# First three weight tiles issued from ScalarE's DMA queue instead of SyncE's

## The diff under test

SyncE's stream leaves out both halves of w0, and w1 and w2. ScalarE issues the first half of w0 behind `vecs`, and the second half, w1 and w2 behind its `warm` activation, ahead of its first split. Buffers, semaphores' targets and the order of the splits stay as they were.

```diff
 LOADS = [("w", 0), ("x", 0)] + [_l for _l in FIRST_SPLITS if _l[0] not in ("w0", "x0")] + [("w", _t) for _t in range(FIRST, N_TILES)]
-STREAM = FIRST_SPLITS + [("w", _t) for _t in range(FIRST, N_TILES)]
+
+BY_ACT = [("w0", 0), ("w0", 1), ("w", 1), ("w", 2)]
+STREAM = [_l for _l in FIRST_SPLITS if _l not in BY_ACT] + [("w", _t) for _t in range(FIRST, N_TILES)]
...
                 if kind == "x0":
                     sp.dma_start(part(raw[RAW_PLACE["x", 0][0]], t), part(x_t[:, 0, :], t)).then_inc(x0_loaded[t], 16)
                     continue
-                if kind == "w0":
-                    sp.dma_start(halved(raw[raw_slot(0)], t), halved(w_stream[0], t)).then_inc(w0_loaded[t], 16)
-                    continue
                 slot, before, _count = RAW_PLACE[kind, t]
...
             act.dma_start(vecs[:], vectors).then_inc(vec_loaded, 16)
-
+            act.dma_start(halved(raw[raw_slot(0)], 0), halved(w_stream[0], 0)).then_inc(w0_loaded[0], 16)
             act.wait_ge(const_ready, 2)
             nc.scalar.activation(warm[:], zero[:], ACT.Exp)
+            act.dma_start(halved(raw[raw_slot(0)], 1), halved(w_stream[0], 1)).then_inc(w0_loaded[1], 16)
+            for t in (1, 2):
+                act.dma_start(raw[raw_slot(t)][:], w_stream[t]).then_inc(raw_loaded[raw_slot(t)], 16)
```

## The program it belongs to

```python
h = rms_norm(x, norm_mix_g[l])
proj = jnp.einsum('bsd,de->bse', h, w_in[l])
u, v, q, f_logit, i_val, g_out, gate_a, gate_b = jnp.split(proj, split_pts, axis=-1)
...                      # gated MLP branch and HGRN2 branch on these eight parts
x = x + jnp.einsum('bsd,de->bse', merged, w_out[l])
h = rms_norm(x, norm_ffn_g[l])
gu = jnp.einsum('bsd,df->bsf', h, w_gate_up[l])
gate, up = jnp.split(gu, [D_FF], axis=-1)
x = x + jnp.einsum('bsf,fd->bsd', jax.nn.silu(gate) * up, w_down[l])
return rms_norm(x, norm_final_g)
```

## Baseline

| | us |
|---|---|
| median of 3 runs | 416.99 |
| lowest to highest of the 3 | 416.47 to 418.53 |
| profiled execution, its own time | 418.78 |
| its span, slowest core (4) | 417.1 |
| spans of the 8 cores | 412.9 to 417.1 |

### One profiled run, no edit

The page is one execution under the profiler, slowest core; times in us unless marked ns, Lnnn a source line. Parts: engine busy times, 40 slices in busy tenths (PEclk is TensorE's granted clock), DMA queues, the critical chain, the costliest instruction groups (busy, mean ns, idle before and its releaser), DMA issues.

```text
span 417.1 us, 5031 instructions; the slowest of 8 cores (412.9 to 417.1 us)
## 1 busy us (share of the span) xinstructions
PE 404.8 (97%) x1930; PEld 336.8 (81%) x1930; DVE 305.9 (73%) x334; ACT 244.1 (59%) x277; POOL 8.7 (2%) x24
## 2 busy tenths in 40 slices
PE   8899999999999999999999999999999999998993
PEld 7688888888888888888888888898788888876882
DVE  3697356776869937789798445275889998688794
ACT  4893233445477826686644334435879877577762
POOL 2000002100000001000000000001000000000000
PEclk9999999999999999999999999999999999999999
DMA  6992116567568538776655164697999999999931
GB/s 162 303 315 79 50 52 152 175 185 221 187 202 225 169 95 199 258 221 195 201 195 152 52 185 144 182 300 197 338 317 325 334 335 331 304 335 334 344 131 50
DMA packets 25143, 88.96 MB, mean 213 GB/s; under 512 B 2976, under 2 KB 3360, under 8 KB 25120
## 3 DMA queue, kind: packets, MB, share of 16 engines
q1 hardware_dynamic: 24048, 85.47, 64.7%
q0 software_dynamic: 928, 3.15, 3.4%
q10 hardware_dynamic: 144, 0.02, 0.0%
HBM read 88.10 MB, written 0.53 MB: 213 GB/s over the span
## 4 chain that ended last, share of the span: by engine, by line
PE 90%; DMA 6%; ACT 1%; issue 1%; SPq 1%; DVE 0%; DVEq 0%
PE proj L1529 14%; PE proj L1531 14%; PE proj L1534 14%; PE proj L1475 6%; PE proj L1477 6%; PE proj L1481 6%; DMA late_raw<-w_stream 4%; PE proj L1392 3%; PE proj L1396 3%; PE proj L1393 3%; PE ps_b L1579 3%; DMA raw<-x_t 2%; PE ps_a L1396 2%; PE ps_a L1392 2%; PE ps_b L1396 2%; PE ps_b L1392 2%
## 5 line engine op out<-in xcount | busy, mean ns | idle before, releaser
L549 ACT CAST w_hi<-raw 128x1024 fp32r<-128x1024 f32 x79 | 82.4, 1048 | 84.1 <-PE proj L1534 43.0
L835 DVE TENSOR_TENSOR w_lo<-raw,w_hi 128x1024 fp32r<-128x1024 f32 x79 | 95.7, 1220 | 40.5 <-ACT w_hi L549 40.1
L835 DVE TENSOR_TENSOR late_split<-late_raw,late_split 128x1024 fp32r<-128x1024 f32 x31 | 37.3, 1217 | 3.6 <-ACT late_split L549 3.6
L1475 PE MATMUL proj<-h_hi,w_hi 128*128 128x512 f32 x112 | 35.4, 397 | 0.0
L549 ACT CAST late_split<-late_raw 128x1024 fp32r<-128x1024 f32 x31 | 32.3, 1051 | 5.3 <-DMA late_raw<-w_stream 5.2
L1477 PE MATMUL proj<-h_lo,w_hi 128*128 128x512 f32 x112 | 34.5, 390 | 0.0
L1481 PE MATMUL proj<-h_hi,w_lo 128*128 128x512 f32 x112 | 34.5, 389 | 0.0
L1529 PE MATMUL proj<-w_hi,h_hi 128*128 128x512 f32 x96 | 30.0, 393 | 0.0
L1534 PE MATMUL proj<-w_lo,h_hi 128*128 128x512 f32 x96 | 29.6, 389 | 0.0
L1531 PE MATMUL proj<-w_hi,h_lo 128*128 128x512 f32 x96 | 29.6, 389 | 0.0
L835 DVE TENSOR_TENSOR w_lo<-raw,late_split 128x1024 fp32r<-128x1024 f32 x23 | 27.8, 1215 | 0.0
(11 more groups left out here) (310 smaller groups left out, 807.2 us busy)
## 6 DMA issues: line engine op xcount, KB each, us to landing
raw<-w_stream SPq DMA_DIRECT2D x102, 512.0 KB, 5.4
late_raw<-w_stream SPq DMA_DIRECT2D x51, 512.0 KB, 11.1
x_apart<-x_t SPq DMA_DIRECT2D x4, 512.0 KB, 13.2
raw<-x_t SPq DMA_DIRECT2D x3, 512.0 KB, 10.1
raw<-w_stream SPq DMA_DIRECT2D x2, 256.0 KB, 4.8
spatial<-w_spatial POOLq DMA_DIRECT2D x1, 512.0 KB, 6.2
hgrn_g<-rows POOLq DMA_DIRECT2D x1, 512.0 KB, 8.8
mixed<-rows POOLq DMA_DIRECT2D x1, 512.0 KB, 7.1
```

The source lines that it names most:

```text
L549: nc.scalar.copy(w_hi[h][:], raw[slot][:]).then_inc(w_hi_ready, 1)
L835: nc.vector.tensor_tensor(lo[:], src[:], f32(hi[:]), ALU.subtract).then_inc(w_lo_ready, 1)
L1475: nc.tensor.matmul(halved(out, b), hi, halved(h_hi[:, k, :], b), start=(k == 0), stop=False)
```

## Timing with the edit

The edit hardly moved the run time (+0.45%).

| | before | after |
|---|---|---|
| median of 21 runs, us | 417.34 | 419.9 |
| lowest, us | 416.32 | 417.9 |
| profiled execution, its own time, us | 418.78 | 420.61 |
| its span, slowest core (4 in both), us | 417.1 | 418.9 |

The ratio of the times, after to before, is 1.0045 with a 95% interval of 1.0028 to 1.0062: the change costs 1.9 us (1.2 to 2.6). Executions in which one die ran at a lower clock are left out of every comparison: 5 of the 21 of the kernel after (the median of its other 16 is 419.5 us) and, on the chip of the first four experiments, 23 of the 30 of the kernel before.

The account below looks back on a forecast made before the run. TensorE, nearly gapless from about 14 us, was taken to bound the kernel, its second step's start hanging on x1's landing: -0.9 (earlier issue) - 0.5 (fuller columns) + 1.8 (sharing) = +0.4 us, so 417.4 us, range 414.9 to 419.9.

Parts of the forecast that it names:

- the main mechanism: DMA queues ahead of x1: w1 and w2 run beside it at equal right, 0.5 MB more before x1 completes, 1.5 to 2.1 us.
- The term of the forecast that was right: x1's landing in the first stage: -0.9 us earlier issue, -0.5 us filled columns, +1.8 us sharing, sum +0.4 us.
- the 1.8 and the 1.4 of the sum: x1's landing: 1.8 us later by sharing with w1 and w2; against it 0.9 us earlier issue and 0.5 us filled columns.
- the thin columns at 4 to 6 us: DMA traffic at 4 to 6 us, engines 30 to 60% busy: filling it was to gain perhaps 0.5 us.
- The step that missed: Start of the kernel, ahead of x1: ScalarE's late start was called covered, x0's last split ending at 9.83 us; no cost counted.
- the late start of ScalarE: ScalarE starts its splits behind its issues: covered, since x0's last split ends at 9.83 us, long before x1 lands.
- The term that was left out: Behind x1: splits are packed, so a shift of x1's landing goes one for one into the end.

Follow-up runs that it names:

- the first four experiments: Changed kernel with w0's first half back in SyncE's queue (421.1 us), with w1 and w2 back (418.5), with 14 warm-up products (418.8), and unaltered (418.4).
- second trace: Trace of the changed kernel, unaltered, run again on another chip: median 418.4 us of 6 runs, ratio 0.9955 to the kernel before.
- the repeated run: The changed kernel, unaltered, run again on another chip: median 418.4 us of 6 runs, ratio 0.9955 to the kernel before.

## Looking back

### Why the prediction was right, and where it missed

The forecast was 417.4 us, 0.4 us over the time before, in a range of 414.9 to 419.9. Measured were 419.9 us, at the very edge of the range, with nothing to spare, and a ratio of 1.0045 (1.0028 to 1.0062), which is 1.9 us. The direction and the main mechanism held, the size was too small by more than a factor of four.

**Main cause.** All loads run on the same 16 DMA engines, and two queues with work take turns on them, so what is needed first comes later as soon as something else stands in the other queue. By 12 us the second queue of core 4 had moved 1.11 MB and the queue of x 1.21, where the one queue before had moved 2.07. Two things needed early came late by it: the first half of w0, which went into the second queue itself (split at 6.11 us instead of 4.00 in the mean of the cores), and x1, x2 and w1, because w1 and w2 now ran beside x. The end of the first stage, read as the start of the forget gate's first product, moved from 51.37 us to 52.85 (52.40 in a second trace). With w1 and w2 put back into SyncE's queue and only w0 left with ScalarE it was 51.54. The mean span of all cores on that chip was 413.8 us before, 414.4 with only w0 moved and 415.2 with the whole change, so w1 and w2 make 0.8 of the 1.4 us and w0 0.6.

With the opposite, the first half of w0 put back and w1 and w2 left in the second queue, the first stage ended at 54.43 and the kernel took 421.1 us against 418.4 for the changed one on that chip: w1 and w2 then pushed the split of x0's last piece from 8.3 us, in the kernel before, to 12.4. Issuing w1 and w2 later brought x0 and x1 back by about 3 us in that arrangement, which shows that what delays x is their competition and not the second queue as such. It did not bring the end of the stage back to 51.37 (53.19 us), since w1 then came late itself.

**The term of the forecast that was right.** x1 was to land 0.4 us later: 0.9 us earlier by its issue, 0.5 us by fuller engines, 1.8 us later by sharing. The split of x1 moved from 11.87 to 12.25 us in the mean, and to 12.38 in the second trace: +0.4 and +0.5 us. With w1 and w2 back in the queue of x it was split at 10.66 us, so their sharing costs 1.6 to 1.7 us, and the rest gains 1.2, near the 1.8 and the 1.4 of the sum. The gain did not come from where it was expected, the thin columns at 4 to 6 us: on core 4, from which they were read, the two queues moved 0.22 MB there against 0.24 before, and what made their amount greater (2.31 MB by 12 us against 2.09) came mostly from 8 us on.

**The step that missed.** The prediction held that everything ahead of x1 was covered, and spoke of the late start of ScalarE only. The first half of w0 itself went into the second queue, where it is issued 0.44 us later and shares with x0. With w1 and w2 taken out of that queue it was still split at 5.59 us, so it isn't mainly they that delay it; which part the later issue has and which x0 was not tried. TensorE, which used to start at 5.4 us, then started at 7.3 us in the mean, and on three cores (0, 3 and 4; 10.17 us on the slowest) the products of x0 ended after x1 was ready. With the changed kernel the step after x0 began at x1's split plus 1.3 us on five cores, and 1.6, 1.0 and 4.1 us beyond that on the three others: 0.8 us in the mean of eight (0.2 us in the second trace). The forecast had put this term at nothing.

**The term that was left out.** Behind x1 the prediction took the rest to shift along with it. x2 moved by 1.3 us, three times as far as x1 (13.98 to 15.29 us), since w1 and w2 compete with it as well, and ScalarE splits w1 behind x2 (15.97 to 17.30 us). The slack there had been nil on core 4: w1's remainder was ready at 19.26 us for a step that began at 19.28. In the changed kernel TensorE waited 0.1 to 0.4 us for that remainder on four cores, and the stage from the first step that needs x1 to its end took 0.3 us longer in the mean. The three together, 0.4 + 0.8 + 0.3, are the 1.5 us of the first trace; in the second, 0.5 + 0.2 + 0.3 make its 1.0.

**The clock.** The core that set the time of the profiled execution lost 4.4 us in the first stage (56.32 against 51.92 us). TensorE had been idle 4.6 us waiting for w0, its granted clock fell to 0.50 (1.2 GHz), and its first pair of products took 1.19 us and the next five 0.85 instead of 0.45 us each. That agrees with the Trainium skill, "TensorE: Matmul & The Clock Gate", section "Part 1: The HAM clock gate", which has the clock follow how busy the engine was of late. The three cores that were late for x1 are the three with products at that pace. Their 24 products of x0 took 7.2, 7.3 and 8.2 us; core 7, which began them as late as core 0 (at 7.4 us) and had none at that pace, took 5.7. From these an estimate: without half pace core 0 would have been 1.5 us earlier, core 4 2.5, and core 3 in time for x1 (1.0), together 5.0 us over eight cores. That makes 0.6 of the 0.8 us of the step that missed, and in the same way all of the 0.2 us in the second trace. So the late load costs mostly through the pace of the products behind it, on some cores much and on the others nothing. Warm-up products made longer, 14 instead of 10, left one core with slow pairs instead of three; the stage ended at 52.63 us and the kernel took 418.8 us, no less, but x1 and w1 came later in that trace, so it doesn't refute the estimate.

**What stays open.** The split among these parts is known for the mean core only, and from one or two traces each. The whole time is that of the slowest core, and a repeat on another chip contradicts the first comparison: there the changed kernel's ratio was 0.9955 (0.9923 to 0.9987) and that with only w0 moved 0.9983 (0.9936 to 1.0031), with medians of 418.4 and 418.5 us against 418.6 for the 7 runs of the kernel before, while the mean spans of all cores stood at 415.2, 414.4 and 413.8 us. So the mean core lost time on that chip; that the change lengthens the whole time is shown by the first comparison alone. One source of the scatter stands in the traces: the slowest core of the run with the longer warm-up waited for a weight tile near 379 us, then ran at a granted clock of 0.50 for 3.4 us, and took 366.6 us behind the first stage where the others took 361.7 to 363.2. What makes that tile late was not looked into. Nor was it tried why the DMA engines are partly idle around 4 to 5 us on core 4, with one queue and with two; core 1 of the kernel before shows no such dip.

### What to carry to other kernels

A single queue was also an order of priority here: nothing issued later by another engine could come between. Loads moved to a second queue saved issue time (0.9 us for x1) but took equal turns with what was needed first, so count the bytes of both queues up to the moment of the first need, and move only loads that would have come at that moment anyway. Read the first load of the chain in this sum as well as the last, and compare starts of a stage over all cores when the slowest core's time scatters as much as the effect.

### What was not expected of the hardware

The numbers fit turns by packets, not by bytes. With the first half of w0 put back, from 6 to 10 us of core 0, 222 packets of the weight queue carried 0.79 MB and 244 of the x queue 0.35 MB, and the other seven cores were alike. So a load of small rows loses against one of large rows beside it.

TensorE's first products can run at half pace where the profile's clock shows nothing of it. Core 0 of the changed kernel (in the profiled execution of the result) had been idle for 1.6 us; the chain of waits has its pairs at 0.85 us, and the windows have the granted clock at 1.00 there:

```profile
7.33 1.19 PE proj L1438 x2
8.53 0.85 PE proj L1441 x2
9.38 0.85 PE proj L1444 x2
```
```profile
8.00:10.00 2.00, 2.00 (x6) 1.56 (x5) 1.14 (x3) 1.23 (x2) 0.00 (x0) 1.00 1.08 293
```

Six products in 2 us are what core 4 did at a granted clock of 0.50; at full pace, 12 to 14 us of this core, there were 11. In the second trace of the same kernel, core 3 started 14 products in a row 0.42 us or more apart, at a recorded clock of 1.00. After idle times of the same length (1.6 us before the first product on core 1 of the repeated run, 1.8 us on core 7 of the first) other cores ran at full pace, so the durations have to be read, not the clock alone.
